# Column-wise token order in the neighbourhood heads, and twelve weight units split and parked during the first projection

**Profile.** How to read it: one execution, slowest core, us unless ns; L and a number is a source line. 1 busy time by engine, 2 the same in 40 slices (tenths; PEclk the granted TensorE clock), 3 DMA queues, 4 the chain that set the end, 5 groups by cost and what they waited for, 6 DMA issues and landing times.

```text
span 2462.7 us, 28863 instructions
## 1 busy us (share of the span) xinstructions
PE 2302.7 (94%) x11232; PEld 1814.8 (74%) x11232; DVE 1173.0 (48%) x1895; ACT 591.2 (24%) x831; POOL 982.5 (40%) x600
## 2 busy tenths in 40 slices
PE   7999999998989399999689999899999999999997
PEld 6888799997877266666466556678888888888875
DVE  7996444444632322222478877755432243233135
ACT  3100266566641211111131004222110011011011
POOL 2333554565632665810302872224233332332324
PEclk9999999999999799999899999899999999999998
DMA  4231253334541777932632221211111111111103
GB/s 155 78 120 69 68 185 120 118 125 154 176 162 52 274 292 287 349 126 81 252 120 103 79 92 51 102 36 51 44 44 42 60 46 41 60 47 37 63 26 112
DMA packets 89908, 277.01 MB, mean 112 GB/s; under 512 B 6896, under 2 KB 38768, under 8 KB 82608
## 3 DMA queue, kind: packets, MB, share of 16 engines
q1 hardware_dynamic: 71120, 188.84, 21.7%
q0 software_dynamic: 8576, 45.42, 5.0%
q10 hardware_dynamic: 10080, 40.90, 4.3%
HBM read 198.59 MB, written 76.55 MB: 112 GB/s over the span
## 4 chain that ended last, share of the span: by engine, by line
PE 80%; DVE 8%; POOL 4%; DMA 3%; issue 3%; ACT 2%; SPq 0%; DVEq 0%; POOLq 0%; ACTq 0%
PE ps L869 15%; PE ps L871 15%; PE ps L873 15%; PE ps L991 6%; PE ps L1088 4%; PE ps L968 3%; PE ps L977 3%; PE ps L1072 2%; PE ps L1068 2%; PE ps L1070 2%; PE ps L1069 2%; PE ps L851 1%; PE ps L854 1%; PE ps L853 1%; PE ps L1056 1%
## 5 line engine op out<-in xcount | busy, mean ns | idle before, releaser
L869 PE MATMUL ps<-work_part 128*128 128x512 f32 x1760 | 548.0, 393 | 2.8 <-DVE work L2363 1.7
L873 PE MATMUL ps<-work_part 128*128 128x512 f32 x1760 | 542.4, 389 | 0.0
L647 POOL CAST work_part<-ring 128x1024 fp32r<-128x1024 f32 (+2 forms) x124 | 118.6, 956 | 784.3 <-PE ps L873 659.7
L869 PEld LDWEIGHTS ps<-work_part 128*128 128x128 f32 x1760 | 329.9, 188 | 77.3 <-issue 6.8
L873 PEld LDWEIGHTS ps<-work_part 128*128 128x128 f32 x1760 | 330.7, 188 | 69.2
L871 PE MATMUL ps<-work_part 128*128 128x512 f32 x1152 | 354.6, 389 | 0.0
L651 POOL TENSOR_TENSOR work_part<-ring,work_part 128x1024 fp32r<-128x1024 f32 (+2 forms) x124 | 281.4, 2269 | 15.9 <-PE ps L1286 6.1
L871 PEld LDWEIGHTS ps<-work_part 128*128 128x128 f32 x1152 | 216.2, 188 | 44.9
L991 PE MATMUL ps<-work,hT 128*128 128x64 f32 x1600 | 196.2, 273 | 2.5 <-ACT hT L1417 2.5
L991 PEld LDWEIGHTS ps<-work,hT 128*128 128x128 f32 x1600 | 190.4, 193 | 4.5 <-ACT hT L1417 2.3
L871 PE MATMUL ps<-hT_part,work_part 128*128 128x512 f32 x608 | 188.0, 391 | 0.0
(11 more groups left out here) (374 smaller groups left out, 3506.1 us busy)
## 6 DMA issues: line engine op xcount, KB each, us to landing
pages<-w_moe SPq DMA_DIRECT2D x16, 2048.0 KB, 9.5
ring<-w_up_units SPq DMA_DIRECT2D x44, 512.0 KB, 3.2
ring<-w_in_units SPq DMA_DIRECT2D x42, 512.0 KB, 3.7
w_parts<-work_part SPq DMA_DIRECT2D x36, 512.0 KB, 3.5
work_part<-w_parts SPq DMA_DIRECT2D x36, 512.0 KB, 4.0
pages<-w_moe SPq DMA_DIRECT2D x16, 1024.0 KB, 6.4
x_slots<-hT SPq DMA_DIRECT2D x31, 512.0 KB, 5.2
work<-x_slots ACTq DMA_DIRECT2D x31, 512.0 KB, 5.9
```

The costliest lines, as they stand in the source:

```text
L647: pool.tensor_copy(WHI[n % 2][:, 0:cols], w).then_inc(whi_ready, 1)
L869: pe.matmul(ps[:, c], whi[:, w], hi[k][:, c], start=(k == 0), stop=False)
L873: mm = pe.matmul(ps[:, c], wlo[:, w], hi[k][:, c], start=False, stop=(k == len(hi) - 1))
```

**Old kernel.**

- median of 3 runs: 2463.29 us (2463.03 to 2469.86)
- the profiled execution, span: 2462.7 us (no time of its own is listed beside the span)
- TensorE busy over the span: 2302.7 us, 94%
- GpSimd busy over the span: 982.5 us, 40%
- ScalarE, VectorE busy over the span: 591.2 us, 1173.0 us
- chain that ended last, by engine: PE 80%, DVE 8%, POOL 4%, DMA 3%, issue 3%, ACT 2%

**Reference program.**

```python
def first_block(x, ...):
    hn = rms_norm(h, norm_mix_g)
    proj = hn @ w_in                       # 1024 x 3072: q, k, v of 16 heads of 64
    y_dil = dilated_mixture_attention(...) # 8 heads, keys over the whole sequence
    y_na = neighbourhood_attention(...)    # 8 heads, tokens as a grid of 16 rows x 64 columns
    y = concat([rms_norm(y_dil), rms_norm(y_na)])
    h = h + y @ w_out
    ...                                    # mixture of experts, then the second block

def neighbourhood_attention(q, k, v, rpb):
    # query (r, c) sees the keys of an 8 x 16 window, clamped at the border
    row_start = clip(r - 4, 0, 16 - 8)
    col_start = clip(c - 8, 0, 64 - 16)
    s = q . k * 64**-0.5 + rpb[dr, dc]     # masked outside of the window
    return softmax(s) @ v
```

**Change tried.**

1. In the neighbourhood heads the tokens are put column by column (16 tokens to a column), so a query tile of 128 tokens is eight columns of the grid. It then needs the tile before, its own and the tile after: three key tiles, or two at either end (22 per head, where it was 36). The reordering is done where q and k leave PSUM (ScalarE writes with a stride), where v leaves PSUM (VectorE), and is undone where the heads' output leaves PSUM (ScalarE). The bias strip has 896 columns, where it was 1,536.
2. Of the 18 units of the second block's input projection the first twelve are loaded, split and parked during the first projection, through buffers that are still free there. The other six are split in heads 1 to 6.
3. Some semaphores are merged, to make room for four new ones.

```diff
-NF, NI = 7 * P, 5 * P
+NA_ROWS, NA_COLS = 16, 64
+NI, NE = 3 * P, 2 * P
+NA_STRIP = NI + 2 * NE
+EARLY = 12
 def key_tiles(h, i):
     if h < 8:
         return 0, 8
-    return (max(i - 2, 0), min(i + 3, 8)) if 2 <= i <= 5 else ((0, 4) if i < 2 else (4, 8))
+    return max(i - 1, 0), min(i + 2, 8)
...
+        EARLY_RAW = [Wp[12], Wp[14]]
+        def in2_split(n):
+            if n < EARLY:
+                return Wr[13 + 2 * (n % 2)][:, :], Wr[12 + 2 * (n % 2)][:, :]
+            return Wr[38][:, :], Wr[37][:, :]
...
# SyncE
             def load_in2(n):
-                sp.dma_start(ring[:, 0, :], units[U_IN2 + n]).then_inc(w_loaded[0], 16)
+                if n < EARLY:
+                    sp.dma_start(EARLY_RAW[n % 2], units[U_IN2 + n]).then_inc(early_loaded[n % 2], 16)
+                else:
+                    sp.dma_start(ring[:, 0, :], units[U_IN2 + n]).then_inc(w_loaded[0], 16)
             def park_in2(n):
+                hi, lo = in2_split(n)
                 sp.wait_ge(wlo_ready, order_of[U_IN2 + n] + 1)
...
                 else:
                     sp.dma_start(ring[:, ring_at(u), 0:src.shape[-1]], src).then_inc(w_loaded[ring_at(u)], 16)
+                if u == 4:
+                    load_in2(0)
+                    load_in2(1)
+                if 6 <= u < EARLY + 6:
+                    park_in2(u - 6)
+                if 7 <= u < EARLY + 5:
+                    n = u - 5
+                    sp.wait_ge(early_parked[n % 2], 32 * (n // 2))
+                    load_in2(n)
...
# GpSimd
             for n in range(24):
                 split(n)
+                if 1 <= n <= EARLY:
+                    split_in2(n - 1)
             for h in range(NH):
...
                 pool.wait_ge(qk_parts, 6 * h + 6)
-                split_in2(h)
-            split_in2(16)
-            split_in2(17)
+                if 1 <= h <= 18 - EARLY:
+                    split_in2(EARLY + h - 1)
...
# TensorE, the turn of the neighbourhood heads' output
-                        mm = pe.transpose(ps[:, j * HALF + k * P:j * HALF + (k + 1) * P], ...)
+                        mm = pe.transpose(ps[:, (2 * k + j) * P:(2 * k + j + 1) * P], ...)
...
# ScalarE
-                if m < 16:
+                if m < 16 and m % 8 >= 4:
+                    dst, src = by_rows(Wp[m]), ps[:, :].rearrange("p (r c) -> p r c", c=NA_COLS)
+                elif m < 16:
                     dst, src = Wp[m], ps[:, :]
...
+                if m in (12, 14):
+                    act.wait_ge(early_parked[(m - 12) // 2], 32 * (EARLY // 2))
...
-                    act.activation(W[:, 4:8, i * P:(i + 2) * P].rearrange("p k (j n) -> p j k n", n=P),
-                                   ps[:, :].rearrange("p (j k n) -> p j k n", j=2, n=P), ACT.Copy).then_inc(f_ready, 1)
+                    act.activation(W[:, 4:8, :].rearrange("p k (r c) -> p k c r", c=NA_COLS)[:, :, 8 * i:8 * i + 16, :],
+                                   ps[:, :].rearrange("p (k c r) -> p k c r", k=4, r=NA_ROWS), ACT.Copy).then_inc(f_ready, 1)
...
# VectorE
+                    dve.tensor_tensor(columns(Wp[24]), by_columns(PS[bank(U_VT[m])][:, :]), by_columns(RB), ALU.mult).then_inc(vT_ready, 1)
...
+                        dve.tensor_tensor(columns(Wp[i]), columns(Wp[i]), by_columns(RB), ALU.mult).then_inc(qk_scaled, 1)
...
-                elif 2 <= i <= 5:
-                    bias = st[:, NF:NF + NI]
+                elif 1 <= i <= 6:
+                    bias = st[:, 0:NI]
                 else:
-                    bias = st[:, (3 + k0 - i) * P:(3 + k0 - i) * P + nk]
+                    bias = st[:, NI:NI + NE] if i == 0 else st[:, NI + NE:NA_STRIP]
```

More of the change, by code:

```diff
@@ L125, in par, with by_rows, by_columns, columns @@
             return cst[:, PCOLS[name] + c:PCOLS[name] + c + n]
+        def by_rows(ap):
+            return ap.rearrange("p (c r) -> p r c", r=NA_ROWS)
+        def by_columns(ap):
+            return ap.rearrange("p (r c) -> p c r", c=NA_COLS)
+        def columns(ap):
+            return ap.rearrange("p (c r) -> p c r", r=NA_ROWS)
         def mat(name, c=0, n=P):
@@ L135, in build @@
         x_loaded = [sem(f"x_loaded{i}") for i in range(4)]
+        early_loaded = [sem(f"early_loaded{i}") for i in range(2)]
+        early_parked = [sem(f"early_parked{i}") for i in range(2)]
         cst_loaded = sem("cst_loaded")
         strip_loaded = [sem(f"strip_loaded{i}") for i in range(2)]
-        x_again = sem("x_again")
         s5_loaded = sem("s5_loaded")
@@ L171, in build @@
         up_scaled, slots_ready = sem("up_scaled"), sem("slots_ready")
-        qk_scaled, cst_again = sem("qk_scaled"), sem("cst_again")
+        qk_scaled, reloaded = sem("qk_scaled"), sem("reloaded")
         scores_ready, exp_done, pT_ready, heads_done, f_ready = (
@@ L177, in build @@
             sem("ysq_ready"), sem("yroot_ready"), sem("yscaled"), sem("yhi_ready"), sem("ylo_ready"))
-        gdiff_ready, gexp_done, tdiff_ready, texp_done = (
-            sem("gdiff_ready"), sem("gexp_done"), sem("tdiff_ready"), sem("texp_done"))
+        route_diff, route_exp = sem("route_diff"), sem("route_exp")
         silu_ready = sem("silu_ready")
@@ L207, in build @@
         U_UP = U_OUT2 + 8
-        PARKED = 32 * (U_OUT2 - U_IN2)
+        PARKED = 32 * (U_OUT2 - U_IN2 - EARLY)
         split_units = list(range(0, U_IN2)) + list(range(U_OUT2, len(units)))
         split_of = {u: n for n, u in enumerate(split_units)}
-        parts_order = list(range(0, U_OUT)) + list(range(U_IN2, U_OUT2)) + list(range(U_OUT, U_IN2)) + list(range(U_OUT2, len(units)))
+        parts_order = [0]
+        for u in range(1, U_OUT):
+            parts_order += [u] + ([U_IN2 + u - 1] if u <= EARLY else [])
+        parts_order += list(range(U_IN2 + EARLY, U_OUT2)) + list(range(U_OUT, U_IN2)) + list(range(U_OUT2, len(units)))
         order_of = {u: n for n, u in enumerate(parts_order)}
@@ L228, in build @@
         for u in parts_order:
+            if U_IN2 <= u < U_IN2 + EARLY:
+                continue
             at_ring = 0 if in2(u) else ring_at(u)
@@ L301, in build @@
         U_QKV += [take(1) for m in range(2, 7)]
-        n_mix = add_late_norm(Hp, "norm_mix", [Wp[22], Wp[23], Wp[15]], mix_use, take(1), (BHI, [hTr[t][:, :] for t in range(NT)]))
+        n_mix = add_late_norm(Hp, "norm_mix", [Wp[22], Wp[23], Wp[11]], mix_use, take(1), (BHI, [hTr[t][:, :] for t in range(NT)]))
         U_QKV += [take(1) for m in range(7, 16)]
@@ L441, in build @@
         emptied[P_LOGIT] = (logit_ready, 1)
-        emptied[P_ROUTE], emptied[P_RANK] = (gdiff_ready, 1), (rank_read, 1)
+        emptied[P_ROUTE], emptied[P_RANK] = (route_diff, 1), (rank_read, 1)
         for b in range(NBLK):
@@ L564, in load_in2 @@
             def load_in2(n):
-                sp.dma_start(ring[:, 0, :], units[U_IN2 + n]).then_inc(w_loaded[0], 16)
+                if n < EARLY:
+                    sp.dma_start(EARLY_RAW[n % 2], units[U_IN2 + n]).then_inc(early_loaded[n % 2], 16)
+                else:
+                    sp.dma_start(ring[:, 0, :], units[U_IN2 + n]).then_inc(w_loaded[0], 16)
             def park_in2(n):
+                hi, lo = in2_split(n)
                 sp.wait_ge(wlo_ready, order_of[U_IN2 + n] + 1)
[L569 to L573, removed]
+                sent = early_parked[n % 2] if n < EARLY else parked
+                sp.dma_start(w2_parts[n, 0], hi.bitcast(f32)).then_inc(sent, 16)
+                sp.dma_start(w2_parts[n, 1], lo.bitcast(f32)).then_inc(sent, 16)
             def load_x(i):
@@ L590, in _ @@
                     sp.wait_ge(wlo_ready, order_of[U_OUT - 3] + 1)
-                    load_in2(0)
+                    load_in2(EARLY)
                     sp.wait_ge(zero_set, 1)
[L593 to L598, removed]
+                    for b in range(NBLK):
+                        if b >= 4:
+                            sp.wait_ge(scores_ready, NU // (NBLK + 1) * (b - 3))
+                        sp.dma_start(x_slots[b * P:(b + 1) * P, :].rearrange("p (k n) -> p k n", n=P), ZERO.unsqueeze(1).to_broadcast([P, NT, P])).then_inc(slots_zeroed, 16)
+                        n = EARLY + (b - 5) // 2
+                        if b % 2 == 1 and EARLY <= n < 18:
+                            park_in2(n)
+                            if n + 1 < 18:
+                                sp.wait_ge(parked, 32 * (n + 1 - EARLY))
+                                load_in2(n + 1)
                 if u == U_OUT + 2:
@@ L655, in split_in2 @@
                 u = U_IN2 + n
[L656 to L660, removed]
+                hi, lo = in2_split(n)
+                if n < EARLY:
+                    raw = EARLY_RAW[n % 2]
+                    pool.wait_ge(early_loaded[n % 2], 16 * (n // 2 + 1))
+                    if n >= 2:
+                        pool.wait_ge(early_parked[n % 2], 32 * (n // 2))
+                else:
+                    raw = ring[:, 0, :]
+                    pool.wait_ge(w_loaded[0], raw_loads[u])
```

(58 more changed lines are left out.)

**Estimate beforehand.** TensorE was taken to set the pace in the neighbourhood heads and be busy throughout the first projection. Savings of 37 and 5 us minus a 21 us loss gave 21 us less: 2442 us, range 2412 to 2472 us.

**Effect.** The kernel now needs 0.62% more time.

| | before | changed |
|---|---|---|
| median | 2465.69 us (4 runs) | 2479.05 us (4 runs, 2475.15 to 2487.0) |
| ratio | 1 | 1.0062, 95% interval 1.0039 to 1.0086 |
| span of the profiled execution | 2462.7 us | 2474.4 us |
| TensorE busy | 2302.7 us, 94% | 2277.9 us, 92% |

The change made the kernel slower by 0.6% (the two medians alone give 1.0054). TensorE has 25 us less to do and still ends 11.7 us later.

What follows compares the result with a forecast made beforehand.

Steps and rivals of the forecast that it cites:

- What sets the pace of the neighbourhood heads, and 37 us less over eight of them: Neighbourhood heads: TensorE sets the pace; plain head 17.1 to 12.5 us, 18 to 24 with side work; 37 us less.
- 5 us less at the end of the heads: After the heads: the last units' stores, loads and splits no longer hold up the output projection; 5 us less.
- A loss of 21 us in the first projection: First projection: GpSimd waits 6 us per early load, rounds take 13 us against 10.3; nine rounds lose 21 us after slack.
- The other side that was named, a 10 us wait and 2481 us: First projection: load wait 10 us, rounds 17 us, 60 us lost, about 2481 us; chance of slower 0.15.
- "Two splits fit" in a unit's time: First projection: two GpSimd splits of 3.5 us each fit in the 10.3 us of a unit.

**Why the prediction was wrong.**

The kernel became slower because splitting and parking twelve weight units during the first projection delays the heads by 41.7 us, while the column order wins back only 30.7 us in heads 8 to 15. In each round of the projection (one unit of its own and one of the twelve early units) GpSimd waited 8.4 us on the mean for the early unit's load, which SyncE issues only in that round, behind three other transfers; so a round lasted longer than TensorE needs for a unit, and TensorE ran dry. The column order alone took 2444.37 us against 2463.71; the parking alone took 2504.56 us. By the medians 19 us won and 41 us lost make 22 us, where the full change lost 13. In the profiled executions, read at the output projection's last wait, the two make 13 us and the full change 11, so the halves nearly add up; the medians' larger gap is not taken apart.

- *What sets the pace of the neighbourhood heads, and 37 us less over eight of them.* TensorE's and the other engines' work did shrink with the key tiles, and the size was nearly right: 131.7 us instead of 162.4. Only part of the reason was wrong. The forecast took GpSimd's relief from the units as a condition; with the column order alone, units still in the heads, they lasted 128.9 us. The heads won 6 us less than forecast. TensorE was idle for 17 of 132 us in them (14 of 162 before), and its mean granted clock was 0.90 (0.98 before), so it ran part of the time at the lower of its two levels (1.2 and 2.4 GHz); no run separates what that cost.
- *5 us less at the end of the heads.* From the last scores to the output projection's last wait are 29.2 us instead of 32.8, so 3.6 us. With the column order alone the units that are left hold TensorE 18.7 us there, so against that run the early parking is worth 13 us at that place. With the row order it also shortened heads 8 to 15 by 4 us.
- *A loss of 21 us in the first projection.* This step failed. The mechanism was named: SyncE issues an early unit's load only after the split just ahead of it, behind a ring load and two stores, and GpSimd waits. The term was mis-sized: 6 us of waiting were estimated from a store and a load in the heads, and 7.9 to 9.6 us were measured, 8.4 on the mean. In the round that was looked at, 1.3 us of issuing and 6.5 us to the landing, behind 1.5 MB, stand in a row. Rounds were 14.9 to 17.3 us, 15.8 on the mean, not 13, against TensorE's 10.9 (the forecast had 10.3); nine such rounds lose 44 us, and the heads began 41.7 us late.
- *The other side that was named, a 10 us wait and 2481 us.* It is close to what was measured (2479.05), and was given too little weight, but the closeness is in part luck. It had 60 us lost in the projection and 42 won in and after the heads; measured were 41.7 and 34.3, and errors of both signs cancel.
- *"Two splits fit" in a unit's time.* They fit GpSimd, but not VectorE, which the forecast left out. With the load issued first in its round, GpSimd's wait halved (84.0 to 41.0 us over ten loads), the rounds fell to 10.7 to 12.4 us and TensorE no longer waited for GpSimd, but the kernel only came down to 2464.24 us. TensorE now stood 16.6 us in one wait for VectorE's inverse of the norm, and the heads began 26.1 us late; the other 9.5 us are not taken apart. With GpSimd's work on the early units cut to 8 columns, and the same loads and stores, the heads began at 277.68 us (277.61 before the change) and the kernel took 2435.67 us. So under the wait for the load lay a second limit of 26 us, set by GpSimd's second split: VectorE operations of 0.17 us took up to 2.25 us beside it, and the inverse came at 113.1 us instead of 85.3. The warning stood in the profile before: VectorE was busy 56.96 us of the 62 from 62 to 124 us.

A chain of waits names the one thing that ends last. In the changed kernel it was the load, and VectorE's delay (its inverse at 99.0 us instead of 85.3) was hidden behind it: TensorE had no wait for the inverse there.

Also not taken apart: between the first split of head 0 and the scores of head 7 the changed kernel lost 3.8 us more, each half of the change alone about 1.2 us.

**What to carry to other kernels.**

Idle time of an engine was not free room here: work put there paid for how its input arrived and for what its instructions did to another engine. Before moving work to GpSimd, look at VectorE's busy share in that stretch and at what waits behind it. When a helper engine's step is "load, then work" in a fixed order, issue the load a round sooner or first in its round; then look for the limit under it before counting the gain.

**What the runs showed of the hardware.**

- VectorE's operations on 8 columns last 0.17 us, and up to 2.25 us when GpSimd subtracts two 128x1024 tiles (2.40 us) at that time. The Trainium skill's page "SBUF — State Buffer", section "SBUF: two separate sides", says that VectorE and GpSimd share one pair of ports as an exclusive lock, held for a whole instruction, against VectorE operations with two SBUF inputs or in a two-port mode. The trace agrees: the stretched operation (85.28 to 87.52 us) ends with GpSimd's (at 87.51). One that starts just before GpSimd's (85.08 against 85.11) keeps its 0.17 us, and a reciprocal, which reads one tile, kept its usual 0.20 us inside a subtraction (74.58 us; GpSimd's ran from 74.41 to 76.81).
- A load of 512 KB that stands behind 1.5 MB on the same queue landed 6.5 us after its issue (median of ten); first in its round, with the same bytes behind it, 3.9 us after. The page "DMA: Bandwidth & Descriptors" of the Trainium skill, section "Queues, rings and completion order", says that each DMA engine takes a queue's descriptors in order. The trace agrees, in that the load's place alone makes 2.6 us of difference.
- ScalarE's copy of the heads' output out of PSUM, 128x1024, took 1.02 us with rows of 128 elements in a row and 1.99 us (median of four, 1.95 to 2.02) when it writes every 64th element.
